# Sums of squares of the head norms as two one-pass products, with the rest made by GpSimd

### What is the reference?

```python
def rmsnorm(x, g):
    xf = x.astype(jnp.float32)
    y = xf * lax.rsqrt(jnp.mean(xf * xf, axis=-1, keepdims=True) + NORM_EPS)
    return (y * g.astype(jnp.float32)).astype(x.dtype)

z = xn @ w_in                        # (tokens, 2048) @ (2048, 12,368 columns)
q, k, v, iq, ik, iw, cz, ga, gb = jnp.split(z, ...)
q = rmsnorm(q.reshape(B, T, N_HEADS, HEAD_DIM), q_g)    # 8 heads x 128
k = rmsnorm(k.reshape(B, T, N_HEADS, HEAD_DIM), k_g)    # 8 heads x 128
```

### What was edited?

ScalarE squares the result of a unit twice, into sq (float32) and into sqh (fp32r, rounded). GpSimd subtracts them, sql = sq - sqh. TensorE adds the products of sqh and of sql with the ones, both in fp32r, and now waits for GpSimd's semaphore sq_lo in place of ScalarE's sq_done. The semaphore ln_dn, for which nothing waited, goes. The two new tiles are placed in SBUF last but one and two.

```diff
             pool.dma_start(Tb[:], bass.AP(tensor=gscr, offset=P - 1, ap=[[RELW - 1, P], [P * RELW, H], [1, NP]])).then_inc(tb_mv, 16)
             pool.dma_start(O["conv_sample"][0, :, 0:CTX - Q], I["state_conv"][0, :, Q:CTX]).then_inc(cs_wr, 16)
+
+            def squares_low(g):
+                for s in range(4):
+                    pool.wait_ge(sq_done, g * 4 + (s + 1))
+                    pool.tensor_tensor(sql[:, s % 2, :], sq[:, s % 2, :], sqh[:, s % 2, :].bitcast(F32), ALU.subtract).then_inc(sq_lo, 1)
+
+            loop(pool, GN["qk"], squares_low)
             pool.wait_ge(nm_done, 2 + 2 * H)
...
             def qk_evacuate(g, s):
                 done(G0["qk"] + g, s)
-                act.activation(sq[:, s % 2, :], G[s % 2][:, 0:NT], ACT.Square).then_inc(sq_done, 1)
+                act.activation(sq[:, s % 2, :], G[s % 2][:, 0:NT], ACT.Square)
+                act.activation(sqh[:, s % 2, :], G[s % 2][:, 0:NT], ACT.Square).then_inc(sq_done, 1)
                 act.activation(QK[:, bass.ds(g * 4 + s, 1), :], G[s % 2][:, None, 0:NT], ACT.Copy).then_inc(ev[s % 2], 1)
...
                 def squares(s):
-                    pe.wait_ge(sq_done, g * 4 + (s + 1))
+                    pe.wait_ge(sq_lo, g * 4 + (s + 1))
                     pe.wait_ge(sqrt_done, g * 4 + (s + 1))
-                    mm(MB[s % 2][:, 0:NT], ones[:], sq[:, s % 2, :]).then_inc(st_done, 1)
+                    mm(MB[s % 2][:, 0:NT], ones[:].bitcast(F32R), sqh[:, s % 2, :], True, False)
+                    mm(MB[s % 2][:, 0:NT], ones[:].bitcast(F32R), sql[:, s % 2, :], False, True).then_inc(st_done, 1)
```

More of the change, by code:

```diff
@@ L201 @@
     ("QK", [P, 2 * H, NT], F32, ST_INDEX, ST_KOUT), ("identR", [P, P], F32R, ST_A, ST_PROMPT),
-    ("sq", [P, 2, NT], F32, ST_INDEX, ST_QK), ("rt", [P, 2, NT], F32, ST_QK, ST_QK),
+    ("sq", [P, 2, NT], F32, ST_INDEX, ST_QK), ("sqh", [P, 2, NT], F32R, ST_INDEX, ST_QK), ("sql", [P, 2, NT], F32R, ST_INDEX, ST_QK), ("rt", [P, 2, NT], F32, ST_QK, ST_QK),
     ("vT", [P, 2, NT], F32, ST_V, ST_V), ("vtok", [P, 2, CC], F32, ST_V, ST_KOUT),
@@ L221 @@
 ]
-PLACING = ("gt iwT oT sel SGA ML kTs Ws identR rt hT relb xs QK L wrow ub sq2 vst relx OH Wp ya ikTa at sq Sp ikT IW osb "
-           "vtok xtok xTs oh vT m8p e8 Ss gsb iqx PTn sct rf cms ikst crt sqa iqs iwtok qsz rln cblk esel kst bT7 v2 Tb "
-           "qm sgt csq rp ut pairM cmp SGB iqT yp ktok Lp uss CL utok m8s ustok iktok vs CH rl prow bNw yblk pT ").split()
+PLACING = ("gt iwT oT sel SGA ML kTs Ws identR rt hT relb xs QK L wrow ub sq2 vst relx OH Wp ya ikTa at sq Sp ikT IW osb vtok "
+           "xtok xTs oh vT m8p e8 Ss gsb iqx PTn sct rf cms ikst crt sqa iqs iwtok qsz rln cblk esel kst bT7 v2 Tb qm sgt csq "
+           "rp ut pairM cmp SGB iqT yp ktok Lp uss CL utok m8s ustok iktok vs CH rl prow bNw yblk sqh sql pT ").split()
 def layer(nc, I, O):
@@ L281, in layer @@
     CONV = CW + 4
-    sqa = T["sqa"]
+    sqa, sqh, sql = T["sqa"], T["sqh"], T["sql"]
     ysum, csa = [ub[:, 0, NQ:NQ + SEQ], ub[:, 1, NQ:NQ + NS]], csq[:, 0, :]
@@ L319, in layer @@
         pp_mm, pp_relu, pp_acc, o_ik = sem("pp_mm"), sem("pp_relu"), sem("pp_acc"), sem("o_ik")
-        sq_done, st_done, sqrt_done, nm_done, vtr, vk_done = sem("sq_done"), sem("st_done"), sem("sqrt_done"), sem("nm_done"), sem("vtr"), sem("vk_done")
+        sq_done, sq_lo, st_done, sqrt_done, nm_done, vtr, vk_done = sem("sq_done"), sem("sq_lo"), sem("st_done"), sem("sqrt_done"), sem("nm_done"), sem("vtr"), sem("vk_done")
         p_mask = sem("p_mask")
         p_qk, p_lg, p_max, p_exp, p_nrm, p_tr, p_cp, p_pv, p_o = (sem(x) for x in ("p_qk", "p_lg", "p_max", "p_exp", "p_nrm", "p_tr", "p_cp", "p_pv", "p_o"))
-        ko_tr, ko_cp, ko_wr, v_wr, ln_mm, ln_dn, qs_dn, qz = sem("ko_tr"), sem("ko_cp"), sems("ko_wr", 4), sem("v_wr"), sem("ln_mm"), sem("ln_dn"), sem("qs_dn"), sem("qz")
+        ko_tr, ko_cp, ko_wr, v_wr, ln_mm, qs_dn, qz = sem("ko_tr"), sem("ko_cp"), sems("ko_wr", 4), sem("v_wr"), sem("ln_mm"), sem("qs_dn"), sem("qz")
         side_ld, sc_tr, sc_cp, ub_z, cs_wr = sem("side_ld"), sem("sc_tr"), sem("sc_cp"), sem("ub_z"), sem("cs_wr")
@@ L1234, in _ @@
             dve.scalar_tensor_tensor(L[:, :, PAST:LW], MB[1][:, 4 * NS:8 * NS].rearrange("p (g x) -> p g x", g=B // 2), SC,
-                                     biasR[:, None, B_NEW:B_FAR].to_broadcast([P, B // 2, NS]), ALU.mult, ALU.add).then_inc(ln_dn, 1)
+                                     biasR[:, None, B_NEW:B_FAR].to_broadcast([P, B // 2, NS]), ALU.mult, ALU.add)
             for g in range(B // 2):
```

### What did one profiled run look like?

One profiled execution on the slowest core, in us unless ns is written; L12 is line 12 of the kernel. 1 busy time (PEld: TensorE's weight loads), 2 busy tenths in 40 slices (PEclk: granted clock), 3 DMA queues, 4 the chain that ended last, 5 costly groups with the idle time before them and its releaser, 6 DMA issues.

```text
span 2040.0 us, 39182 instructions
## 1 busy us (share of the span) xinstructions
PE 1983.4 (97%) x13909; PEld 1898.6 (93%) x13909; DVE 1243.5 (61%) x2304; ACT 870.4 (43%) x1614; POOL 147.3 (7%) x264
## 2 busy tenths in 40 slices
PE   6999999899999999999999999999999999999997
PEld 5968989899987889999999999999999999999997
DVE  5249997566668998756655555544455544455564
ACT  6335444443344334365445454433343433344442
POOL 6300000111122210010000000000000000000000
PEclk9899999999999999999999999999999999999999
DMA  9375553677778985557555555555555555555585
GB/s 244 98 131 153 133 154 97 197 240 245 248 232 294 329 268 145 145 145 205 155 145 145 151 153 149 144 147 157 150 144 150 156 147 144 152 157 145 145 210 130
DMA packets 566835, 350.63 MB, mean 172 GB/s; under 512 B 37218, under 2 KB 546426, under 8 KB 566351
## 3 DMA queue, kind: packets, MB, share of 16 engines
q1 hardware_dynamic: 523600, 264.08, 48.1%
q0 software_dynamic: 24640, 82.06, 12.2%
q10 hardware_dynamic: 18496, 3.15, 0.8%
HBM read 338.91 MB, written 10.83 MB: 171 GB/s over the span
## 4 chain that ended last, share of the span: by engine, by line
PE 69%; DVE 0%; DMA 0%; ACT 0%; issue 0%; POOLq 0%; POOL 0%; DVEq 0%; ACTq 0%
PE psG L1457 22%; PE psG L1458 21%; PE psG L1459 21%; PE psS L1454 2%; PE psM L1459 1%; PE psM L1457 1%; PE psM L1458 1%; PE psT L1451 0%; DMA vst<-in_cache_v 0%; DVE OL L1319 0%; PE psM L1454 0%; PE psM L1829 0%; POOLq L445 0%; ACT WH L580 0%; ACT utok L809 0%
## 5 line engine op out<-in xcount | busy, mean ns | idle before, releaser
L976 DVE TENSOR_TENSOR WL<-RAW,WH 128x512 fp32r<-128x512 f32 (+1 forms) x996 | 673.2, 690 | 606.6 <-ACT WH L580 604.6
L580 ACT ACTIVATE WH<-RAW 128x512 fp32r<-128x512 f32 (+1 forms) x996 | 613.5, 628 | 822.8 <-PE psG L1459 759.3
L1457 PE MATMUL psG<-XH,WH 128*128 128x320 f32 (+1 forms) x2688 | 846.8, 315 | 6.7 <-DVE WL L976 5.1
L1458 PE MATMUL psG<-XL,WH 128*128 128x320 f32 (+1 forms) x2688 | 837.0, 311 | 0.0
L1459 PE MATMUL psG<-XH,WL 128*128 128x320 f32 (+1 forms) x2688 | 835.1, 311 | 0.0
L1457 PEld LDWEIGHTS psG<-XH,WH 128*128 128x128 f32 x2688 | 506.6, 188 | 29.4 <-issue 24.8
L1458 PEld LDWEIGHTS psG<-XL,WH 128*128 128x128 f32 x2688 | 506.6, 188 | 0.9
L1459 PEld LDWEIGHTS psG<-XH,WL 128*128 128x128 f32 x2688 | 507.1, 189 | 0.0
L1457 PE MATMUL psG<-MH,WH 128*128 128x320 f32 x960 | 296.5, 309 | 0.3 <-DVE ML L1419 0.3
L1458 PE MATMUL psG<-ML,WH 128*128 128x320 f32 x960 | 296.5, 309 | 0.0
L1459 PE MATMUL psG<-MH,WL 128*128 128x320 f32 x960 | 296.5, 309 | 0.0
(11 more groups left out here) (344 smaller groups left out, 1539.4 us busy)
## 6 DMA issues: line engine op xcount, KB each, us to landing
RAW<-in_w_in SPq DMA_DIRECT2D x160, 512.0 KB, 5.1
RAW<-in_w_ffn_down SPq DMA_DIRECT2D x96, 512.0 KB, 4.8
RAW<-in_w_ffn_gate SPq DMA_DIRECT2D x88, 512.0 KB, 4.7
RAW<-in_w_ffn_up SPq DMA_DIRECT2D x88, 512.0 KB, 4.9
kst<-in_cache_k POOLq DMA_DIRECT2D x64, 512.0 KB, 3.6
vst<-in_cache_v POOLq DMA_DIRECT2D x64, 512.0 KB, 5.8
RAW<-in_w_out SPq DMA_DIRECT2D x32, 512.0 KB, 4.6
RAW<-in_w_attn_br SPq DMA_DIRECT2D x16, 512.0 KB, 5.0
```

Source lines behind the costliest of these rows:

```text
L580: act.activation(WH[:, s % 2, 4 * r:4 * r + 4, c], RAW[:, s, 4 * r:4 * r + 4, c], ACT.Copy).then_inc(hi_done, 1)
L976: dve.tensor_tensor(WL[:, s, k, c], RAW[:, s, k, c], WH[:, s % 2, k, c].bitcast(F32), ALU.subtract).then_inc(lo_done, 1)
L1457: pe.matmul(out, WH[:, s % 2, k], hi, start=start, stop=False)
L1458: pe.matmul(out, WH[:, s % 2, k], lo, start=False, stop=False)
```

### How fast was the old version?

| | |
|---|---|
| time, median of 3 | 2042.72 us (2041.43 to 2042.73) |
| profiled execution, span | 2040.0 us |
| PE busy | 1983.4 us (97%) |
| DVE busy | 1243.5 us (61%) |
| ACT busy | 870.4 us (43%) |
| POOL busy | 147.3 us (7%) |
| PE, DVE, ACT busy from 200 to 225 us | 24.51, 24.02, 11.26 us, at a granted clock of 1.00 |

### What happened to the run time?

About level: a run takes 0.28% more time than it did.

The changed kernel takes 2047.11 us (median of 8 runs, 2045.24 to 2049.11) where the kernel before takes 2042.72 us: a ratio of 1.0028, with a 95% interval of 1.0018 to 1.0037. The profiled spans are 2044.5 us and 2040.0 us.

What follows compares the result with a forecast made beforehand. TensorE was taken to set the pace in the query/key stage, VectorE close behind; -3.9 + 6.0 + 5.2 - 3.0 = +4.3 us, less about 2 us absorbed, gave about +2.3 us: 2045.0 us, range 2042 to 2048.5 us.

Steps and rivals of the forecast that it cites:

- The saving on the products: Query/key stage, TensorE: two one-pass products replace the four-pass square product, removing 0.24 us per unit, about 3.9 us over 16.
- The waits at the ends of the groups: Query/key stage, end of each group of four units: TensorE's wait grows by about 1.5 us, four times, 6.0 us.
- The first stall: First group of the query/key stage: TensorE waits about 5.2 us, as GpSimd issues transfers until 169.94 before its first subtraction.
- the 3.0 us of waits for VectorE's low parts: Query/key stage: TensorE's later waits for VectorE's low parts, 3.0 us, should vanish, since VectorE's chain does not shift.
- The delay at the end of the stage: End of the query/key stage: saving, longer group-end waits, first stall and vanished low-part waits sum to +4.3 us.
- The 2 us that the value stage would absorb: Value stage: about 2 us of the shift is absorbed, as VectorE runs some 3 us behind TensorE.
- the predicted 2.3 us: Whole kernel: net slowdown of about +2.3 us, close to no change, giving 2045.0 us.
- GpSimd slowing VectorE: Query/key stage: 16 GpSimd subtractions slow VectorE and nothing is absorbed, ending near 2048 us; chance of slower 0.25.

### Why the time came out slightly longer, as predicted, though one step failed and one size was off

**The main cause.** TensorE, which sets the pace, has to wait for a chain of second square and GpSimd subtraction where no other work covers it. Its waits in the query/key stage went from 5.8 to 13.9 us, and up to about 4.5 us more went into the half clock behind three of them; the one-pass products give back about 3.9 us. That makes 8.7 us by this count, and 8.1 us were measured up to the last square product. With ScalarE's two squares and GpSimd's 16 subtractions kept, but no wait of TensorE for GpSimd, the last square product came 0.3 us later than before the change in place of 8.1, the first logit product behind it 3.3 us later in place of 7.7, and the kernel took 2043.52 us (ratio 1.0012) in place of 2047.11 (ratio 1.0028). The 3.3 us that stay are VectorE's, as said below.

**The saving on the products** was put at 0.24 us a unit, 3.9 us in all. Right for a unit: 7.98 us became 7.72. But it could not be had whole. With the one-pass products alone, without second square or GpSimd, the last square product came 1.6 us sooner, the first logit product 0.9 us, and the time was 2040.98 us against 2041.53, a ratio with 1 in its interval. Two things take the rest. VectorE is about as long as TensorE in this stage: nothing was gained up to the last wait for its low parts, and TensorE waited longer for it at the logits (3.0 us, 2.1 before). And a shorter square product right ahead of the wait at a group's end only lengthens that wait, which went from 0.49 to 0.75 us.

**The waits at the ends of the groups** were expected to grow by 6.0 us in four. Right in the sum: they are 2.06 to 2.12 us, 8.4 together, where they were 2.4 together. The parts were off both ways: the subtraction took 0.92 us in the median where 1.08 was counted, and the 0.26 us that the shorter product ahead of the wait no longer covers was left out.

**The first stall** was expected at 5.2 us, since GpSimd issues two transfers before its first subtraction. Right: 5.52 us in place of 0.4. With the first two rests made before those transfers this wait was 0.4 us again and the stage 3.0 us shorter, as other waits took its place. That the 3.0 us of waits for VectorE's low parts would vanish in return held as well.

**The delay at the end of the stage** was put at 4.3 us. It is 8.0 us, so this size was off. What the sum left out is the clock. Behind the first wait and two of the group ends TensorE was granted half its speed, at about 1.5 us each time. With the group-end waits filled with 12 products each, which nothing needs, the granted clock stayed at 1.00 there and the stage became 2.5 us shorter, with more work done.

**The 2 us that the value stage would absorb.** This step failed in its mechanism. VectorE was expected to run 3 us behind TensorE on a clock of its own, so that TensorE's delay would be caught by it. VectorE moved with TensorE instead: it waits for weights that ScalarE rounds only once TensorE is done with the old ones, and only 0.4 us were absorbed up to the first logit product. The 5 us that were given back lie 90 us later. The kernel before pauses there for 3.36 us (2.40 us in a second trace) between two small products for no semaphore, and runs at half clock afterwards; none of six other programs has that pause in its one trace. So it seems to go with that program, and not with its work. What in the program's code makes it was not tried. Every changed kernel gains by its absence: from the first logit product to the first product of the cached keys it is 107.4 and 107.7 us with the pause, and 102.3 to 103.9 us in the six without.

So the predicted 2.3 us stand against 4.4 us, as a delay of 8 us, not 4.3, less what the pause gave back, not less what VectorE caught, and with 1.6 us more from a half-clock stretch at 792 us. That the total is near is in part luck: the errors offset each other, and nothing in the forecast pointed to the pause.

**GpSimd slowing VectorE** was named as the way to a clearly slower kernel. It does slow it: a low part took 736 ns in place of 684. In the kernel as changed this hides behind TensorE's waits, during which VectorE idles 5.0 us. Once they are gone it is the limit: without TensorE's wait for GpSimd, and also with the first two rests made early and the waits at the group ends filled with products that nothing needs, the stage up to the first logit product took 146.9 and 147.1 us, against 143.6 before and 142.7 without GpSimd. The 4.2 us between the first and the last of these belong to the second square and GpSimd together; they were not run apart. The low parts alone were busy 40.9 us in place of 38.7, so about 2.2 us of the 4.2 are GpSimd's, if all of them lie on the path. Among the kernels without the pause this half of the cost and that of TensorE's wait are alike: 2040.98 us with the one-pass products alone, 2043.52 with the second square and the subtractions beside them, 2047.11 with TensorE waiting for them; in the stage 142.7, 146.9 and 151.3 us.

What stays open: the times differ by about as much as their intervals are wide, so the order among the experiments rests on one trace each, two for the kernel before. Where half-clock stretches fall varies between executions too: one near 790 us, worth 1.6 us of the 4.5 between the first two traces, stands in four of the six traces of changed kernels and in neither of the kernel before. And with the one-pass products alone the trace is 2.4 to 3.3 us shorter than the two traces before the change from the indexer's last sum to the end, mostly for want of the pause, while the medians differ by 0.55 us: its ratio's interval reaches from 0.9985 to 1.0005, so the times do not settle what the products save by themselves.

### What carries over to other kernels?

Before shortening an operation on the engine that sets the pace, find the places where its input is awaited with nothing in between, and price the longer chain there: 0.24 us saved in each of 16 units went against 1.6 us at each group's end, and a helper engine's first task also waits for all that stands ahead of it in its queue. A wait of 2 us on TensorE can cost a further 1.5 us by the clock, as half clock followed five of eight such waits here, so count it in, or order the work so that the next unit covers it. And when one engine is freed, look at the one beside it: here VectorE was 96% busy and took back much of the gain. Compare stages as well as whole times: a pause elsewhere, missing in every changed kernel, hid 3.5 to 5 us here.

### What did the hardware show that was not expected?

- TensorE fell to half clock behind waits of 2.06 and 2.12 us at two of four group ends, each time for about 3.4 us; behind the other two, of the same length, it did not. With the first two rests made early it fell behind three of four (3.00, 2.06 and 2.50 us), not behind another of 2.06. It also fell behind waits of 1.76 and 2.45 us at the end of the first group in two other kernels, and never behind those of 0.49 and 0.96 us before the change. With 12 products that nothing needs ahead of the wait (0.23 to 0.29 us of wait left, in one case 1.13) it did so at none of eight group ends.
- A VectorE subtraction of 128x512 with both inputs in SBUF and a GpSimd subtraction of 128x336 hold each other up: four of the former took 3.19 us with one of the latter in their time, and 2.49 us without. The Trainium skill, SBUF — State Buffer, section "SBUF: two separate sides", describes VectorE and GpSimd as sharing a port pair that one of them holds for a whole instruction, also when a VectorE operation with two SBUF inputs meets a GpSimd operation that reads SBUF. The trace agrees as far as it goes: the run of low parts lengthened by 0.70 us, less than the 0.96 us of the subtraction that fell into it. Whether one instruction blocks the other whole or both go slower, these rows do not tell.
- A straight run of small products stopped for 2.4 to 3.4 us with nothing to wait for, twice at the same product of the same program, and in the traces of none of six programs that differ from it only elsewhere.
